# A convolution, sparse-attention and mixture-of-experts trunk on one core: two VectorE splits moved, fillers cut, the output stored in quarters

## The chip, the core and the metric

The kernel runs on one core of a Trainium2 chip. The core has five engines with instruction queues of their own: TensorE (PE, with its weight loads as PEld), VectorE (DVE), ScalarE (ACT), GpSimd (POOL) and SyncE (SP, which here only issues DMA transfers). They meet at semaphores. The metric is the device time of one execution in microseconds (us). Before the change three timed runs gave 906.83, 907.7 and 908.81; the median is 907.7.

## The reference

The input `x` is 256 tokens of 1024 float32 channels. Two layers follow, each with a mixture of experts behind it:

```python
h = x
h = h + conformer_conv(rmsnorm(h, a_norm), ...)     # u = h @ w_in; a * sigmoid(b); 31-tap depthwise
                                                    # convolution; rmsnorm; silu; @ w_out
h = h + moe_ffn(rmsnorm(h, ffn_norm[0]), ...)
shared = nsa_shared_kv(h, ...)                      # keys and values of three branches
h = h + nsa_attention(rmsnorm(h, b_norm), ..., shared)   # 16 heads, 4 key/value groups; a compressed,
                                                    # a selected and a window branch, gated and summed
h = h + moe_ffn(rmsnorm(h, ffn_norm[1]), ...)
```

`moe_ffn` has 16 experts in 4 groups. Each token takes the best group by the sum of its two highest scores, and in it the two best experts; `(silu(h @ w1) * (h @ w3)) @ w2` of width 512 is summed by normalised gates. The output is `h`, 256 x 1024 float32.

## The kernel before

**Stages.** `build` runs four blocks one after the other, with a barrier between them: `conv_phase`, `moe_phase` for layer 0, `att_phase`, `moe_phase` for layer 1. A last block waits for the output (`s_end`). The residual `h` stays in on-chip memory as two chunks of 128 tokens, `M.h[:, c]`.

**Weights as a stream.** All large weights come in 220 chunks of 1 MB (128 x 2048 float32), numbered through the kernel (class `Stream`): 12 for the convolution, 96 for layer 0's experts, 16 for attention (from `ATT0` = 108), 96 for layer 1's experts. Products work on float32 values cut into two parts: ACT rounds a chunk to `hi` (`split_hi`, L219), DVE forms `lo = raw - hi` (`split_lo`, L225), and PE takes three products a block (`mm3`, L169 to L171). There are 6 raw buffers (`RAWS`) and 3 of each part (`PARTS`). `split_hi` waits for the landed chunk and for PE to be done with the part buffer; `split_lo` waits for its `hi`. SP (`load_after`) waits for chunk n's `lo` and then loads chunk n + 6, strictly in order. Each engine's order of work is written out by hand, so a split stands at a fixed place in DVE's queue.

**Convolution.** Three of the eight channel groups (`DVE_CONV` = 0, 2, 7) get their 31 taps on DVE, one instruction a tap (L605), summed up in L610; five get theirs on PE. ACT squares each group (L523), PE sums the squares (L745), ACT takes the root (L553) and DVE the reciprocal (L652). From it `z` (L657), silu (L557), the parts of y (L559, L663) and the output product (L785) follow. The splits of chunks 8, 9 and 10 stand between DVE's last taps. Ahead of the reciprocal stands `wg_lo`, a small subtraction (L649) for a later stage.

**Routing.** At the start of `moe_phase` PE turns `h` (16 transposes, `turn_pe`, L306), ACT and DVE scale four pieces each into `hT` (L1230, L1270), PE multiplies them by the router's weights (L1193), DVE copies the sums (L1276), PE adds them up (L1199), and ACT takes the sigmoid (L1235), for which its table is loaded ahead with a dummy (L1232). A chain of small DVE instructions picks the groups.

**Fillers.** `keep_clock` (L315) issues small matmuls (128 x 128, bf16) whose output nobody reads. They stand in PE's queue in front of the next product. The routing has 16 of them between the transposes and the router's products, the entry to attention 30 between the transposes and the first projection.

**Attention.** At the entry PE turns `h`; ACT and DVE form `HK` and `HQ`, two scaled copies of the turned `h` in two parts (`low_parts`, L1904). PE projects keys, values and queries. Query half b is evicted by ACT and DVE (`take_q`), squared by ACT (L1787), reduced by DVE (`q_ms`, L1953), rooted by ACT (L1791) and rescaled by DVE (`scale_q`). Then 16 items run as a pipeline, one a step s: PE's scores of item s (L1571, L1574), DVE's maximum (`highest`, L2019), ACT's exponentials (L1851), PE's turn (L1588) and DVE's and ACT's copies, PE's values (L1607), and DVE's `combine` of item s - 4. Steps 2, 5, 9, 11, 12 and 14 have extra work of the compressed branch and of the output projection. `next_split(n)` is DVE's split of chunk `ATT0` + n + 3; `next_split(10)`, chunk `ATT0` + 13, stands ahead of `q_ms(1)`, and its weights are used in the output projection at the end of the stage.

**Output.** At the end of layer 1's experts DVE adds four pieces of 128 x 512 to `h` in the order `SCATTER` = (chunk 0, left), (1, left), (0, right), (1, right) (L1081), each with a step of the semaphore `res`. SP stores chunk 0 when `res` is 3 and chunk 1 when it is 4. A second set of stores in `body` runs only where a group has more than 128 tokens.

Of the kernel before, what the change touches and what calls it, by code (L numbers as in the profile page):

```python
# [13 lines left out]
P = 128  # L14
SEQ = 256
TC = SEQ // P
D = 1024
KC = D // P
# [16 lines left out]
RAWS, PARTS = 6, 3  # L35
# [275 lines left out]
def keep_clock(pe, M, bank, times):  # L311


    for _ in range(times):
        pe.matmul(M.ps[:, bank, 0:P], M.identb[:], M.identb[:], start=True, stop=True)  # L315
# [16 lines left out]
STEP_TAPS = 9  # L332
# [11 lines left out]
def conv_phase(nc, M, T, sem, old, st):  # L344
# [55 lines left out]
    with nc.Block() as block:  # L400
# [165 lines left out]
        def _(dve):  # L566
# [66 lines left out]
            for c in range(KC):  # L633
# [5 lines left out]
                else:  # L639
# [2 lines left out]
                    taps(ready(c, STEP_TAPS))  # L642
                    if c > KC - PARTS:
                        st.split_lo(dve, c + PARTS - 1)
            taps(STEP_TAPS)
            st.split_lo(dve, KC + PARTS - 1)
            taps(len(todo))
            dve.wait_ge(s_smallh, 1)
            v.tensor_tensor(M.wg[1][:], WG, M.wg[0][:], ALU.subtract).then_inc(s_smalll, 1)  # L649
            dve.wait_ge(s_cev, len(PE_CONV))  # L650
            dve.wait_ge(s_sd, 1)
            v.reciprocal(RSTD[:, 1], RSTD[:, 1]).then_inc(s_rs, 1)  # L652
# [429 lines left out]
    return n_over  # L1082


def store(sp, M, out, c):
    sp.dma_start(out[0][0, c * P:(c + 1) * P, :], M.h[:, c]).then_inc(out[1], 16)


def moe_phase(nc, M, T, sem, old, layer, st, base, again, out):
# [4 lines left out]
    s = X.s  # L1094
# [39 lines left out]
    with nc.Block() as block:  # L1134
        @block.sync
        def _(sp):
# [2 lines left out]
            n = sp.value_load(M.ovf[0:1, 0:1], min_val=0, max_val=1)  # L1139
            g = sp.value_load(M.ovf[0:1, 1:2], min_val=0, max_val=EGROUPS - 1)  # L1140
            if out is not None:
                for c in range(TC):
                    sp.wait_ge(s.res, 3 + c)
                    store(sp, M, out, c)

            def load(i):
                w, e, x = O.order[i]
# [5 lines left out]
            def body():  # L1153
                if more:
                    for i in range(total, total + RAWS):
                        sp.wait_ge(st.landed[i % RAWS], 16 * (i // RAWS + 1))
                else:
                    sp.wait_ge(st.lo, total)
                for i in range(len(O.order)):
                    if i >= RAWS:  # L1160
                        sp.wait_ge(o_st.lo, i - RAWS + 1)
                    load(i)
                if more:
                    sp.wait_ge(o_st.lo, len(O.order))
                    for i in range(total, total + RAWS):
                        src = st.chunks[i]
                        dst = M.raw[:, i % RAWS, :].rearrange("p (k f) -> p k f", k=src.shape[1])
                        sp.dma_start(dst, src).then_inc(again, 16)
                    sp.wait_ge(again, 16 * RAWS)
                if out is not None:  # L1170
                    sp.wait_ge(O.s.res, 4)
                    for c in range(TC):
                        sp.wait_ge(out[1], 16 * (TC + c))
                        store(sp, M, out, c)
                    sp.wait_ge(out[1], 16 * 2 * TC)

            when(sp, n, body)

# [5 lines left out]
        def _(pe):  # L1184
            B = M.ps[:, RANKS, :]
            for b in range(4):
                turn_pe(pe, M, b, M.h).then_inc(s_turned, 1)
            keep_clock(pe, M, SPARE, 16)
            for i in range(KC):
                k = 4 * (i % 2) + i // 2  # L1190
                pe.wait_ge(s_hTa if k < 4 else s_hTd, i // 2 + 1)
# [182 lines left out]
KV_GAIN, Q_GAIN = 2, 3  # L1374
ITEMS = TC * 2 * HPG
X1_STEP, X2_STEP, X3_STEP, KC0_STEP, KC1_STEP, X4_STEP = 2, 5, 9, 11, 12, 14
T0, O0 = 4, 6


# [5 lines left out]
def att_phase(nc, M, T, sem, old, st):  # L1385
# [41 lines left out]
    with nc.Block() as block:  # L1427
# [24 lines left out]
        def _(pe):  # L1452
            B = M.ps

            for b in range(4):
                turn_pe(pe, M, b, M.h).then_inc(S["h_turned"], 1)
            keep_clock(pe, M, 4, 30)

            def project(n, c, x, w, src, bank):
                for k in range(4):  # L1460
# [432 lines left out]
        def _(dve):  # L1893
# [25 lines left out]
            def next_split(n):  # L1919
                st.split_lo(dve, ATT0 + n + PARTS)  # L1920
# [87 lines left out]
            next_split(9)  # L2008
            take_turned_q(0)
            take_q(1, 5)  # L2010
            next_split(10)
            q_ms(1)

            def highest(i):
# [60 lines left out]
            for s in range(1, ITEMS + 4):  # L2075
# [10 lines left out]
                    next_split(11)  # L2086
                if 0 <= s - 4:
                    combine(s - 4)
                if s == X2_STEP:
                    compressed_max()  # L2090
                if s == X3_STEP:
# [34 lines left out]
def build(nc, T, out):  # L2126
    T = dict(T, scratch=nc.dram_tensor("scratch", [KC, P, TAPS - 1 + SEQ], F32, kind="Internal").ap())
    with ExitStack() as ctx:
# [30 lines left out]
        with nc.Block() as block:  # L2159
            @block.sync  # L2160
            def _(sp):
                sp.wait_ge(s_end, 16 * TC)

            @block.gpsimd
            def _(pool):
                own[0].clear(pool)
# [24 lines left out]
```

## Time and profile before

| | us |
|---|---|
| timed runs, median of three | 907.7 |
| the profiled execution's own time | 911.8 |
| its span, first to last instruction | 910.0 |
| PE busy | 865.6 (95%) |
| DVE busy | 736.5 (81%) |
| ACT busy | 574.0 (63%) |

The profiled execution took 1.8 us beside its span and 4.1 more than the median. In the profile the convolution runs to about 125 us, layer 0's experts to about 423, attention to about 608, layer 1's experts to the end. Each row of a timeline has a start, a duration (from the first start to the last end where several instructions are merged, with their count behind an x), the engine, the source line, the operation and its tiles. In brackets stands the idle time of that engine just before and what ended it. A row of the page's engines has busy time, its share of the span and the instructions; a costly group has its count, then busy time and the mean of one in ns, then the engine's idle time just before these instructions and what ended most of it. A stretch has its length, the busy time of each engine in it with the instructions that touch it, the granted clock of TensorE (1.00 is full speed), the share of the DMA engines that is busy, and GB/s.

### The profile page before, as it was taken

The page shows a single profiled execution, that of the slowest core. Times are in us where ns is not written, and L with a number is a line of the kernel's source. Part 1 is how long each engine was busy: PE and PEld are TensorE (multiplying, and loading weights), DVE is VectorE, ACT ScalarE, POOL GpSimd, SP SyncE. Part 2 cuts the span into 40 slices and gives each one's busy share as a digit, 9 for nine tenths or more (in the row PEclk, how much of TensorE's full clock was granted, in tenths as well). Part 3 has the DMA queues.
Part 4 walks back from the last instruction along what each step waited for, and adds up shares of the span by engine and source line. Part 5 has one row for each costly group of instructions (what it writes and reads, how often), then busy time and mean ns, then how long its engine had stood idle before and what let it go on. Part 6 is the DMA issues. An engine that isn't in the chain of part 4 may idle for free. (4 is left out here: it accounts for less than half of the span.)

```text
span 910.0 us, 11995 instructions
## 1 busy us (share of the span) xinstructions
PE 865.6 (95%) x4818; PEld 722.0 (79%) x4818; DVE 736.5 (81%) x793; ACT 574.0 (63%) x553; POOL 13.2 (1%) x41
## 2 busy tenths in 40 slices
PE   5999789999999999997999898899999999999997
PEld 5987577888888888886888788777888888888885
DVE  3989679889989989994766766769888988988984
ACT  4334556777777777764536733357777777777771
POOL 5000000000000000000000000000000000000000
PEclk7999999999999999998998998999999999999999
DMA  7966244999999999993565200141999999999971
GB/s 228 309 205 173 105 139 144 365 380 358 388 370 376 374 389 374 360 392 116 162 213 188 89 2 1 35 151 55 360 375 366 379 372 393 352 388 374 367 283 49
DMA packets 109826, 238.86 MB, mean 262 GB/s; under 512 B 6651, under 2 KB 19101, under 8 KB 109763
## 3 DMA queue, kind: packets, MB, share of 16 engines
q1 hardware_dynamic: 109648, 237.82, 73.1%
q8 instruction: 43, 0.70, 0.3%
q10 hardware_dynamic: 114, 0.18, 0.1%
q14 instruction: 21, 0.16, 0.1%
HBM read 235.15 MB, written 1.78 MB: 260 GB/s over the span
## 5 line engine op out<-in xcount | busy, mean ns | idle before, releaser
L225 DVE TENSOR_TENSOR lo<-raw,hi 128x2048 fp32r<-128x2048 f32 x216 | 493.7, 2290 | 82.2 <-ACT hi L219 81.7
L219 ACT CAST hi<-raw 128x2048 fp32r<-128x2048 f32 x216 | 413.3, 1914 | 165.5 <-PE ps L171 110.6
L169 PE MATMUL ps<-hi,moe_xg_hi 128*128 128x512 f32 x512 | 202.7, 396 | 0.4 <-DVE lo L225 0.4
L171 PE MATMUL ps<-hi,moe_xg_lo 128*128 128x512 f32 x512 | 199.9, 390 | 0.0
L170 PE MATMUL ps<-lo,moe_xg_hi 128*128 128x512 f32 x512 | 199.6, 390 | 0.0
L171 PEld LDWEIGHTS ps<-hi,moe_xg_lo 128*128 128x128 f32 x512 | 96.2, 188 | 20.4
L169 PEld LDWEIGHTS ps<-hi,moe_xg_hi 128*128 128x128 f32 x512 | 96.2, 188 | 20.1 <-DVE lo L225 1.3
L170 PEld LDWEIGHTS ps<-lo,moe_xg_hi 128*128 128x128 f32 x512 | 96.3, 188 | 19.1
L947 PE MATMUL ps<-hi,moe_gut_lo 128*128 128x512 f32 x256 | 81.5, 389 | 0.0
L947 PE MATMUL ps<-hi,moe_gut_hi 128*128 128x512 f32 x256 | 81.4, 389 | 0.0
L947 PE MATMUL ps<-lo,moe_gut_hi 128*128 128x512 f32 x256 | 81.4, 389 | 0.0
L947 PEld LDWEIGHTS ps<-hi,moe_gut_hi 128*128 128x128 f32 x256 | 48.1, 188 | 10.0
L947 PEld LDWEIGHTS ps<-hi,moe_gut_lo 128*128 128x128 f32 x256 | 48.1, 188 | 9.9
L947 PEld LDWEIGHTS ps<-lo,moe_gut_hi 128*128 128x128 f32 x256 | 48.1, 188 | 9.9
L169 PE MATMUL ps<-conv_hnT_hi,hi 128*128 128x256 f32 x128 | 37.1, 290 | 3.7 <-DVE conv_hnT_lo L580 2.9
L1851 ACT ACTIVATE att_arena<-ps,att_arena 128x256 f32<-128x256 f32 (+1 forms) x64 | 21.7, 423 | 24.3 <-DVE att_arena L2019 24.3
L170 PE MATMUL ps<-conv_hnT_lo,hi 128*128 128x256 f32 x128 | 36.5, 285 | 0.0
L171 PE MATMUL ps<-conv_hnT_hi,lo 128*128 128x256 f32 x128 | 36.5, 285 | 0.0
L605 DVE SCALAR_TENSOR_TENSOR conv_arena<-conv_arena 128x256 f32<-128x256 f32 x87 | 35.7, 480 | 0.0
L169 PEld LDWEIGHTS ps<-conv_hnT_hi,hi 128*128 128x128 f32 x128 | 24.7, 193 | 4.8 <-DVE conv_hnT_lo L580 3.1
L1607 PE MATMUL ps<-att_arena 128*128 128x65 f32 x192 | 25.3, 285 | 2.7 <-DVE att_arena L2034 2.7
L1607 PEld LDWEIGHTS ps<-att_arena 128*128 128x128 f32 x192 | 24.8, 205 | 3.4 <-issue 2.2
(328 smaller groups left out, 1046.2 us busy)
## 6 DMA issues: line engine op xcount, KB each, us to landing
raw<-in_moe_w SPq DMA_DIRECT2D x192, 1024.0 KB, 7.3
raw<-in_a_w_in SPq DMA_DIRECT2D x8, 1024.0 KB, 9.5
raw<-in_w_kv SPq DMA_DIRECT2D x6, 1024.0 KB, 7.2
raw<-in_a_w_out SPq DMA_DIRECT2D x4, 1024.0 KB, 9.2
raw<-in_b_w_in SPq DMA_DIRECT2D x4, 1024.0 KB, 5.2
raw<-in_b_w_out SPq DMA_DIRECT2D x4, 1024.0 KB, 5.1
conv_arena<-scratch SPq DMA_DIRECT2D x15, 142.0 KB, 3.0
h<-in_x SPq DMA_DIRECT2D x2, 512.0 KB, 6.8
```

The costliest lines, as they stand in the source:

```text
L169: pe.matmul(out, x[0], w[0], start=start, stop=False)
L170: pe.matmul(out, x[0], w[1], start=False, stop=False)
L171: return pe.matmul(out, x[1], w[0], start=False, stop=stop)
L219: self.nc.scalar.copy(self.M.hi[:, n % PARTS], self.M.raw[:, n % RAWS]).then_inc(self.hi, self.counted(n))
L225: eng.tensor_tensor(self.M.lo[:, x], self.M.raw[:, n % RAWS], self.M.hi[:, x], ALU.subtract).then_inc(self.lo, self.counted(n))
L605: ins = v.scalar_tensor_tensor(acc, u, w, acc, ALU.mult, ALU.add)
L947: mm = pe.matmul(M.ps[:, Y_BANK + n, :], M.gut[a][:, e % 2, 2 * x + k], w[b][:, k, n * BANK:(n + 1) * BANK], start=(first and x == 0 and k ...
L1607: mm = pe.matmul(out[:, g2, b], ptb[:, i % 2, g2, x * P:(x + 1) * P], val[:, kc, b, 2 * a + g2], start=(g2 == 0 and x == 0), stop=(g2 == 1 ...
L1851: a.activation(pb[:, i % 3, g2, b * SEQ:b * SEQ + nk], scores_bank(i, g2)[:, b, 0:nk], ACT.Exp, bias=nm[:, i, x:x + 1]).then_inc(S["exp"], 1)
```

## The change

Five edits:

1. In the convolution the split of chunk 10 (`KC + PARTS - 1`), which stood 9 taps into the last channel group on DVE, moves behind all taps and behind the small subtraction, ahead of the reciprocal.
2. In the routing (both layers) 8 fillers stand in place of 16.
3. At the entry to attention 4 fillers stand in place of 30.
4. In attention `next_split(10)` moves from ahead of `q_ms(1)` into step 8 of the loop, behind `combine(4)`.
5. The output is stored in four pieces of 128 x 512, each when `res` has reached its number, in place of two of 128 x 1024. The waits for the end count four stores.

```diff
@@ conv_phase, vector
-            taps(STEP_TAPS)
-            st.split_lo(dve, KC + PARTS - 1)
             taps(len(todo))
             dve.wait_ge(s_smallh, 1)
             v.tensor_tensor(M.wg[1][:], WG, M.wg[0][:], ALU.subtract).then_inc(s_smalll, 1)
+            st.split_lo(dve, KC + PARTS - 1)
             dve.wait_ge(s_cev, len(PE_CONV))
             dve.wait_ge(s_sd, 1)
             v.reciprocal(RSTD[:, 1], RSTD[:, 1]).then_inc(s_rs, 1)
@@ store
-def store(sp, M, out, c):
-    sp.dma_start(out[0][0, c * P:(c + 1) * P, :], M.h[:, c]).then_inc(out[1], 16)
+def store(sp, M, out, i):
+    c, half = SCATTER[i]
+    hs = slice(half * 512, (half + 1) * 512)
+    sp.dma_start(out[0][0, c * P:(c + 1) * P, hs], M.h[:, c, hs]).then_inc(out[1], 16)
@@ moe_phase, sync
             if out is not None:
-                for c in range(TC):
-                    sp.wait_ge(s.res, 3 + c)
-                    store(sp, M, out, c)
+                for i in range(len(SCATTER)):
+                    sp.wait_ge(s.res, i + 1)
+                    store(sp, M, out, i)
@@ moe_phase, tensor
-            keep_clock(pe, M, SPARE, 16)
+            keep_clock(pe, M, SPARE, 8)
@@ att_phase
+LATE_SPLIT = 8
@@ att_phase, tensor
-            keep_clock(pe, M, 4, 30)
+            keep_clock(pe, M, 4, 4)
@@ att_phase, vector
             take_q(1, 5)
-            next_split(10)
             q_ms(1)
...
                 if 0 <= s - 4:
                     combine(s - 4)
+                if s == LATE_SPLIT:
+                    next_split(10)
                 if s == X2_STEP:
                     compressed_max()
@@ build, last block, sync
-                sp.wait_ge(s_end, 16 * TC)
+                sp.wait_ge(s_end, 16 * len(SCATTER))
```

## Rows read from the trace of the kernel before

**Rows 1.** The page: busy time by engine, and a group with its releaser.

```profile
PE 865.6 (95%) x4818; PEld 722.0 (79%) x4818; DVE 736.5 (81%) x793; ACT 574.0 (63%) x553; POOL 13.2 (1%) x41
...
L219 ACT CAST hi<-raw 128x2048 fp32r<-128x2048 f32 x216 | 413.3, 1914 | 165.5 <-PE ps L171 110.6
```

**Rows 2.** Timeline of DVE and ACT, end of the convolution.

```profile
87.74 2.29 DVE L225 TENSOR_TENSOR lo<-raw,hi 128x2048 fp32r<-128x2048 f32 x1
...
95.55 0.55 DVE L649 TENSOR_TENSOR wg_lo<-conv_arena,wg_hi 128x384 fp32r<-128x384 f32 x1
...
97.74 0.47 ACT L553 ACTIVATE conv_arena<-ps,conv_arena 128x256 f32<-128x256 f32 x1 [0.85 <-PE ps L745]
...
98.31 1.75 DVE L652 RECIPROCAL conv_arena<-conv_arena 128x256 f32<-128x256 f32 x1 [2.21 <-ACT conv_arena L553]
```

**Rows 3.** Timeline of PE and ACT, routing of layer 0.

```profile
126.94 1.06 PE L315 MATMUL ps<-identb 128*128 128x128 bf16 x16
...
127.93 1.12 PE L1193 MATMUL ps<-moe_hT,rw 128*32 128x256 f32 x16
...
128.32 1.28 ACT L1232 ACT_TABLE_LOAD   x1
...
130.08 0.44 ACT L1235 ACTIVATE moe_small<-ps,stat 128x16 f32<-128x16 f32 x2 [0.27 <-PE ps L1199]
```

**Rows 4.** Timeline of PE and DVE, entry to attention.

```profile
426.67 2.72 PE L306 MATMUL ps<-ident,h 128*128 128x128 f32 x12 [2.20 <-issue]
...
428.02 3.22 DVE L1904 SCALAR_TENSOR_TENSOR att_HK_lo<-ps,gcol,att_HK_hi 128x256 fp32r<-128x256 f32 x8
...
429.19 3.40 PE L315 MATMUL ps<-identb 128*128 128x128 bf16 x30
...
432.09 2.29 DVE L225 TENSOR_TENSOR lo<-raw,hi 128x2048 fp32r<-128x2048 f32 x1 [0.84 <-ACT hi L219]
...
432.35 0.56 PE L169 MATMUL ps<-hi,att_HK_hi 128*128 128x512 f32 x1
```

**Rows 5.** Stretches of attention: us, busy time by engine, granted clock, DMA share, GB/s.

```profile
432.50:433.00 0.50, 0.50 (x4) 0.41 (x4) 0.50 (x1) 0.50 (x3) 0.00 (x0) 0.98 0.15 53
...
511.00:511.50 0.50, 0.50 (x6) 0.12 (x2) 0.50 (x1) 0.00 (x0) 0.00 (x0) 0.52 0.00 0
```

**Rows 6.** Waits of PE, 440 to 486: us in total, times, longest.

```profile
PE ps L1515 <- PE ps L1515: 0.4, 1, 0.4
```

**Rows 7.** Timeline of DVE, ACT and PE, entry to the loop over items.

```profile
503.37 2.28 DVE L225 TENSOR_TENSOR lo<-raw,hi 128x2048 fp32r<-128x2048 f32 x1
...
503.54 1.06 ACT L1787 ACTIVATE att_arena<-att_arena 128x1024 f32<-128x1024 f32 x1
...
506.29 0.39 PE L1574 MATMUL ps<-causal,identb 128*128 128x256 bf16 x2
...
506.90 1.22 DVE L2019 TENSOR_REDUCE att_arena<-ps 128x4 f32<-128x1024 f32 x1
...
508.94 1.57 ACT L1851 ACTIVATE att_arena<-ps,att_arena 128x256 f32<-128x256 f32 x4
...
510.56 0.51 PE L1571 MATMUL ps<-att_kT_hi,att_HK_hi 64*128 64x512 f32 x2 [2.53 <-ACT att_arena L1851]
```

**Rows 8.** Timeline of PE and DVE in the loop, around step 8.

```profile
521.19 1.90 PE L1607 MATMUL ps<-att_arena 128*128 128x65 f32 x16
...
547.73 2.88 PE L1607 MATMUL ps<-att_arena 128*128 128x65 f32 x16 [2.03 <-DVE att_arena L2034]
...
552.19 0.69 DVE L2019 TENSOR_REDUCE att_arena<-ps 128x4 f32<-128x512 f32 x1 [2.11 <-PE ps L1574]
```

**Rows 9.** Timeline of DVE and SP, end of the kernel.

```profile
903.43 2.47 DVE L1081 TENSOR_TENSOR h<-h,ps 128x512 f32<-128x512 f32 x4
...
905.33 0.96 SPq L1086 DMA_DIRECT2D out<-h  x2
```

**Rows 10.** The stores, line 1086: time from issue to landing.

```profile
DMA to landing us min/median/max: 2.7/3.2/3.7
```

More of the change, by code:

```diff
@@ L1171, in body @@
                     sp.wait_ge(O.s.res, 4)
[L1172 to L1175, printed above, removed]
+                    for i in range(len(SCATTER)):
+                        sp.wait_ge(out[1], 16 * (len(SCATTER) + i))
+                        store(sp, M, out, i)
+                    sp.wait_ge(out[1], 16 * 2 * len(SCATTER))
             when(sp, n, body)
```

## The prediction

> **What bounds the kernel now.** First the page's busy times: TensorE (PE) is busy for 95% of the span [rows 1], so an edit pays only where PE, or the chain that PE waits for, stands still. Then the timeline around each place that the diff touches, engine by engine, with the waits in brackets: they show what ended last there. The chain at the end and the transfers' landing times come last. In the two expert stages the splits wait for PE, not for a transfer: ACT's idle time before its 216 is ended by products [rows 1]. So whatever is won ahead of them is handed on as a plain shift to the end. The five edits stand in five different stages, so their gains add.
>
> **1. Convolution: the split of chunk 10 behind the taps.** Now DVE does the split (2.29 us, from 87.74) between the taps of the last channel. The taps close just before the small subtraction at 95.55, ACT's root follows at 97.74 and DVE's reciprocal at 98.31, for which DVE stood idle 2.21 us [rows 2]. Without the split the taps close 2.2 us earlier (2.29 less the 0.09 by which DVE's instructions overlap), the square, sum and root behind them follow, and the root is done at 98.21 - 2.2 = 96.0. The split now stands behind the subtraction, which ends at 96.10 - 2.2 = 93.9, and lasts to 96.15: it lies in the idle time and holds up the reciprocal by about 0.1. Term: 2.1 us. That idle time is the cover; if it were gone, the 2.29 would come back in front of the reciprocal and the gain would be 0. So the ends are 0 and 2.2; I take 2.1, as both durations are rows of this very place. PE needs chunk 10 only in the third quarter of the output product. SP queues the loads in order, so chunk 16's load leaves some 6 us later; the next one waits for a split at 110 anyway, and chunk 16 is first used in the experts.
>
> **2. Routing: 16 fillers to 8, in both layers.** The 16 fillers run from 126.94 to 127.93, 62 ns each, and the router products wait in line behind them [rows 3]. Eight fewer would start these 0.5 us earlier. But they need all eight pieces of hT, whose last is ready near 128.3 (ACT starts its next job, the table load, at 128.32), and behind that come two of the 16 products (70 ns each) and their way out, so the last ends near 128.7, an estimate, instead of 129.05: 0.35. Next in line is ACT: from its table load and a dummy behind it, it falls idle 0.27 before the scores at 130.08, so it can follow by 0.27, or a little more where a score need not wait for the dummy's end. Term 0.3 a layer, and 0.6 for the two, which have the same pattern. Ends: 0 (ACT's table load decides) and 1.0 (2 x 0.5).
>
> **3. Entry to attention: 30 fillers to 4.** PE's 12 remaining transposes start at 426.67 after a stall, the 30 fillers follow at 429.19 and the first product at 432.35 [rows 4]. A filler takes 3.40 / 30 = 113 ns here against 62 in the routing, so TensorE runs at the lower level (1.2 GHz); the granted clock is 0.98 from 432.5 on, full level (2.4 GHz) [rows 5]. The operands are there: DVE's eight HK_lo pieces start at 428.02, 0.40 apart. With 4 fillers products start at 429.19 + 0.45 = 429.65. Up to 432.5 they run at half speed, 0.45 us each (twice the 0.227 between products in step), so about 6.2 are done when the clock rises, against none now: 6.2 x 0.227 = 1.4 us. The second chunk's split ends at 432.09 + 2.29 = 434.4; the 24 products on the first end near 436.5, so there is no new wait. From 440 to 486 PE waits once, 0.4 us for itself [rows 6]. DVE's and ACT's evictions in between wait for PE and follow it. Term 1.4. Upper end 26 x 0.113 = 2.9, if the clock were already full; below, the gain is nothing where 12 products run at the low level (12 x 0.227 = 2.7, the head start), and negative beyond: the slower rival.
>
> **4. Attention: the split of chunk 13 from ahead of q_ms(1) to step 8.** Taken out at 503.37 it frees 2.2 us of DVE, but not all counts. The reduction that it held up needs ACT's square, done at 503.54 + 1.06 = 504.60, so it moves from 505.57 to 504.6. ACT's root, table load and first exponentials, now at 508.94, come 0.95 earlier, and PE's next scores too, at 510.56 after 2.53 idle. DVE's own chain gains little: its first maximum (506.90) needs PE's scores of 506.29 to 506.7, so it moves by 0.17, and so do the rescaling of q, the gates and the second maximum behind it [rows 7]. In this profile PE's idle time is followed by a fall of the granted clock at 511.0 to 0.52 [rows 5]. With 1.6 idle instead of 2.5 that fall may stay away, and turned q would come about 1.2 earlier; with the clock full in both, only 0.2.
>
> Put back at step 8, the split stands in front of the ninth maximum, where DVE now idles 2.11 us until 552.19, as PE's scores are late [rows 8]. 2.28 into 2.11 costs 0.1. But that cover exists because the values at 547.73 took 2.88 us at the low clock, against 1.90 for the same work at 521.19. At full clock the cover shrinks by about 1.4 (0.98, and 0.4 of the scores behind it), the maximum comes 1.5 late, and after some 0.4 of slack PE's turn behind it 1.05. So the edit gives 1.1 with this profile's clock, and 0.2 - 1.05 = -0.9 with no low stretch at either place. I take 0.3 for the timed runs, between the two: they are 4.1 us faster than the profiled one, so the profile's low stretches may be more than theirs. Chunk 19's load also leaves some 46 us later, but is first used in the second expert stage, 60 us on.
>
> The clock page of the Trainium skill ("TensorE: Matmul & The Clock Gate", What's actually happening) says that one kernel has a different number of slow matmuls from run to run. No run here shows it yet; by that rule the two falls need not recur, and the edit would lie nearer to -0.9.
>
> **5. Output in quarters.** Four additions to h run from 903.43 to 905.90; SP issues the two halves at 905.33 and 905.93 [rows 9], which land 2.7 and 3.7 us after issue [rows 10], at 908.0 and 909.6. The span closes 0.4 later. The second lands 1.6 after the first, so a half's bytes take up to 1.6 and a quarter's up to 0.8, behind a latency of at least 1.1. Quarters leave at about 904.15, 904.75, 905.35 and 905.95, SP's issue (0.36) fitting between. In a row at 0.8 the last lands at 904.15 + 1.1 + 4 x 0.8 = 908.45 (gain 1.15); with 0.65 a quarter and no queue at 908.0 (gain 1.6). Term 1.3; the lower end is 0, if the last quarter needs 3.7 as the last half did.
>
> "DMA: Bandwidth & Descriptors" of the Trainium skill (Rules for kernel authors) speaks against quarters: coalesce, 1 MiB or more per transfer. Its fit in "Anatomy of one DMA", 2.0 us and the bytes at 436 GB/s, would have the last quarter land after 2.6, an estimate by that page: gain 1.05, and 5.5 for the sum below. The faster half's 2.7 is under the 3.2 that the fit gives for it, so the sum stays with the rows.
>
> **The sum.** With the profile's own clock: 2.1 + 0.6 + 1.4 + 1.1 + 1.3 = 6.5 from its 911.8 (span 910.0 and 1.8 around it), 905.3. The timed runs have a median of 907.7, 4.1 below. For them 2.1 + 0.6 + 1.4 + 0.3 + 1.3 = 5.7, so 902.0.
>
> **Rivals.**
> (a) The moved split costs what step 4's full-clock case says: -0.9 instead of 0.3, so 903.2. For it: DVE's cover at step 8 is PE's slowness. Against it: PE idles 2.03 just before 547.73, waiting for DVE, and that wait stays.
> (b) The 1.4 of the entry to attention is lost behind it, on a DVE chain: 903.4. For it: DVE's next chain (HQ_lo, split) starts from its own work, not from PE. Against it: each split there is done 4 us or more before PE takes it.
> (c) The first edit doesn't do what it says, since the split's end and not the root releases the reciprocal by more than 0.1, or another wait takes the taps' place: up to 2.1 lost, 904.1. For it: 96.15 and 96.0 are close. Against it: each duration is a row.
> (d) Slower: at the entry to attention the clock stays low, as products come with waits for operands, where fillers have none. Each product at the low level costs 0.227 more; the head start is 2.7 and the other terms together 4.3, so it decides from (2.7 + 4.3) / 0.227 = 31 products, some 14 us at the low level. Over both first chunks, 48 products, it costs 10.9 - 2.7 = 8.2: 907.7 - 4.3 + 8.2 = 911.6. For it: transposes ran from 426.67 with no rise before 432.5. Against it: PE is as busy with products as with fillers, and does more per instruction.
>
> **Chances.** Forecast 0.62; (a) 0.15; (b) 0.08; (c) 0.10; (d) 0.05. A measurement can tell about 0.2%, 1.8 us, from no change. Forecast, (a), (b) and (c) lie below 905.9, save for tails where two come together: faster 0.87, same 0.08, slower 0.05. The forecast's own range is 899.9 to 904.1 (terms 3 and 4 between their inner ends, 1 us of spread as in the runs before); with (a) to (c) 899.2 to 905.2.
>
> **What would show it.** Right: the reciprocal directly behind the split near 96.2; the scores of each routing 0.3 earlier behind the table load; six or so slow products after four fillers; the first exponentials 0.9 earlier against the gate products; four stores, the last landing about 1.3 earlier against the last addition. Wrong: DVE idle still 2 us before the reciprocal; a low clock for more than 12 products at the entry to attention; a long wait of PE for the ninth maximum; a last quarter that lands 3 us or more after issue.

## The result, and the profile after

The changed kernel takes 904.8 us (median of 20 runs, 901.2 to 912.1) against 908.0 for the kernel before (20 runs, 906.0 to 909.1). The medians are 3.2 apart. The ratio over all these runs is 0.9972, with a 95% interval of 0.9960 to 0.9983, so 2.5 us less (1.5 to 3.6); that figure is used from here on. The forecast was 5.7 less. The time lies above the forecast's own range (899.9 to 904.1) and at the upper end of the range with rivals (a) to (c). The profiled execution took 905.9 us, with a span of 904.1, where that of before had 911.8 and 910.0. The runs also spread more, and the spread goes with the granted clock that each run shows: 0.987 in the run of 901.2 us, 0.973 in that of 912.1.

Cut at instructions that both kernels have, the two profiled spans differ as follows (us). Two of the differences are the clock's and not the change's: the profile of before had a low stretch from 483.5 to 490.5 which the second trace of the same kernel (s10) has not, and the traces differ in how long the clock is low in the first 30 us.

| stretch | before | after |
|---|---|---|
| convolution, first DVE job to the reciprocal | 89.0 | 88.0 |
| reciprocal to the first expert stage | 26.9 | 26.9 |
| first expert stage, routing included | 298.7 | 298.8 |
| entry to attention, to the first eviction of products | 19.8 | 17.6 |
| to the last eviction of q | 59.1 | 55.9 |
| to the first exponential | 6.2 | 5.3 |
| loop and the rest of attention | 99.8 | 99.7 |
| second expert stage, routing included, to the last addition's end | 297.2 | 297.2 |
| from there to the span's end | 4.1 | 5.5 |

**Convolution.** The timeline of DVE and ACT after, where [rows 2] showed 2.21 us of idle time in front of the reciprocal:

```profile
94.56 0.55 DVE L647 TENSOR_TENSOR wg_lo<-conv_arena,wg_hi 128x384 fp32r<-128x384 f32 x1
95.03 2.29 DVE L225 TENSOR_TENSOR lo<-raw,hi 128x2048 fp32r<-128x2048 f32 x1
...
96.76 0.48 ACT L553 ACTIVATE conv_arena<-ps,conv_arena 128x256 f32<-128x256 f32 x1 [0.85 <-PE ps L744]
...
97.33 1.75 DVE L651 RECIPROCAL conv_arena<-conv_arena 128x256 f32<-128x256 f32 x1
```

The idle time is gone: the reciprocal follows the split directly, 0.09 behind the root's end (97.24). From the start of PE's last tap products to the reciprocal it was 9.07 and is 6.88.

**Routing of layer 0.** The timeline of PE and ACT, against [rows 3]:

```profile
125.97 0.61 PE L315 MATMUL ps<-identb 128*128 128x128 bf16 x8
126.51 1.56 PE L1194 MATMUL ps<-moe_hT,rw 128*32 128x256 f32 x16
...
127.35 1.28 ACT L1233 ACT_TABLE_LOAD   x1
...
129.11 0.44 ACT L1236 ACTIVATE moe_small<-ps,stat 128x16 f32<-128x16 f32 x2 [0.26 <-PE ps L1200]
```

The 16 router products start 0.45 earlier against their stage's start, and take 1.56 instead of 1.12: they wait for hT among themselves. The last pieces of hT come from ACT and DVE, 3.14 and 3.20 behind the stage's start in both kernels (DVE's four, before):

```profile
126.71 1.66 DVE L1270 TENSOR_SCALAR moe_hT<-ps,gcol 128x256 f32<-128x256 f32 x4
```

The last product ends 3.88 behind the stage's start before and 3.87 after, and the scores come 4.91 behind the stage's start in both kernels (125.17 to 130.08, 124.20 to 129.11). Edit 2 wins nothing here.

**Entry to attention.** PE and DVE after, against [rows 4]:

```profile
422.99 1.50 PE L306 MATMUL ps<-ident,h 128*128 128x128 f32 x12 [3.25 <-PEq L1135]
426.01 0.60 PE L306 MATMUL ps<-ident,h 128*128 128x128 f32 x4 [1.52 <-issue]
426.45 0.39 PE L315 MATMUL ps<-identb 128*128 128x128 bf16 x4
...
427.17 3.22 DVE L1906 SCALAR_TENSOR_TENSOR att_HK_lo<-ps,gcol,att_HK_hi 128x256 fp32r<-128x256 f32 x8
...
427.79 0.47 PE L169 MATMUL ps<-hi,att_HK_hi 128*128 128x512 f32 x1 [0.96 <-DVE att_HK_lo L1906]
```

The stage's first transpose is called PE's restart below. Two things are new. PE's break without any releaser ("issue") stood behind the 4th transpose before and stands behind the 12th now. And the first product waits 0.96 for DVE, whose HK_lo came behind a split that ends at 427.25. Restart to first product is 4.80 instead of 8.50.

**Entry to the loop.** ACT and PE after, against [rows 7]:

```profile
501.78 1.57 ACT L1853 ACTIVATE att_arena<-ps,att_arena 128x256 f32<-128x256 f32 x4
...
503.40 0.50 PE L1573 MATMUL ps<-att_kT_hi,att_HK_hi 64*128 64x512 f32 x2 [1.61 <-ACT att_arena L1853]
```

PE's wait is 1.61 instead of 2.53, as forecast, and the clock, which fell to 0.52 there in [rows 5], stays full behind it:

```profile
503.50:504.00 0.50, 0.50 (x6) 0.39 (x6) 0.50 (x1) 0.00 (x0) 0.00 (x0) 1.00 0.00 0
```

**Step 8**, DVE, against [rows 8]:

```profile
543.70 0.48 DVE L2035 SCALAR_TENSOR_TENSOR att_arena<-ps,att_arena 128x64 f32<-128x64 f32 x2
544.10 2.28 DVE L225 TENSOR_TENSOR lo<-raw,hi 128x2048 fp32r<-128x2048 f32 x1
546.29 0.68 DVE L2020 TENSOR_REDUCE att_arena<-ps 128x4 f32<-128x512 f32 x1
```

The moved split fills the old idle time exactly; in this execution, too, the clock was low there (544.2 to 547.6).

**The stores.** DVE and SP at the end, with the second store alone on the last line, and then the rows of the stores' line (duration of an issue in ns, min/median/max; first and last start), against [rows 9, 10]:

```profile
896.19 2.47 DVE L1080 TENSOR_TENSOR h<-h,ps 128x512 f32<-128x512 f32 x4
...
896.90 2.92 SPq L1087 DMA_DIRECT2D out<-h  x4
...
897.50 1.11 SPq L1087 DMA_DIRECT2D out<-h  x1
```

```profile
L1087 SPq DMA_DIRECT2D out<-h x4: 368/556/1115, 896.9 to 899.4; - x4
...
DMA to landing us min/median/max: 2.5/3.0/4.4
```

The second issue held SP for 1.11 us instead of 0.36, so the third left at 898.65 instead of 898.10 and the fourth at 899.36, 0.70 behind the last addition. That last quarter then took 4.4 to land. The first one, by itself:

```profile
L1087 SPq DMA_DIRECT2D out<-h x1: 368/368/368, 896.9 to 896.9; - x1
...
DMA to landing us min/median/max: 2.9/2.9/2.9
```

From the last addition to the span's end it is 5.48 now and was 4.09.

### The profile page after: what moved, and what is told of

It reads as the page before. It is cut to its first block and busy times, and to the rows that moved or that the text cites. A ratio compares the mean times of both kernels' runs of the same rounds, so it can differ in the third digit from the quotient of the medians.

```text
span 904.1 us, 11913 instructions
## 1 busy us (share of the span) xinstructions
PE 858.9 (95%) x4776; PEld 714.0 (79%) x4776; DVE 735.8 (81%) x793; ACT 573.8 (63%) x553; POOL 13.3 (1%) x41
```

## The experiments

Each kernel was timed beside the kernel before on the same chip, in 6 to 12 runs; s1 to s5 had one chip, which no later run had. No run has the number 2. "E1" to "E5" are the five edits. Microseconds in the table are the ratio's distance from 1 times 907.7.

| run | edits in it | median | ratio, 95% interval | us |
|---|---|---|---|---|
| s1 | E1 | 906.0 | 0.9991, 0.9978 to 1.0004 | -0.8 |
| s3 | E3 | 906.8 | 1.0001, 0.9986 to 1.0016 | +0.1 |
| s4 | E4 | 908.0 | 1.0008, 0.9998 to 1.0019 | +0.7 |
| s5 | E5 | 908.7 | 1.0012, 1.0000 to 1.0024 | +1.1 |
| s6 | E1 to E4 | 903.5 | 0.9955, 0.9938 to 0.9972 | -4.1 |
| s7 | E2 | 905.6 | 0.9974, 0.9960 to 0.9987 | -2.4 |
| s8 | all but E3 | 904.6 | 0.9970, 0.9950 to 0.9989 | -2.7 |
| s9 | all but E4 | 904.5 | 0.9956, 0.9942 to 0.9969 | -4.0 |
| s10 | none | 907.9 | 0.9997, 0.9986 to 1.0008 | -0.3 |
| s11 | no routing filler | 905.1 | 0.9966, 0.9951 to 0.9982 | -3.1 |
| s12 | E1, E2 | 904.1 | 0.9962, 0.9946 to 0.9978 | -3.4 |
| s13 | E1, E2, two queues | 904.2 | 0.9967, 0.9948 to 0.9986 | -3.0 |
| s14 | 16 early fillers out | 904.3 | 0.9961, 0.9947 to 0.9974 | -3.5 |
| s15 | E1, no routing filler, two queues | 904.0 | 0.9958, 0.9942 to 0.9974 | -3.8 |
| s16 | s15 and E3 | 903.1 | 0.9949, 0.9933 to 0.9965 | -4.6 |
| s17 | all but E2 | 904.8 | 0.9960, 0.9944 to 0.9976 | -3.6 |
| s18 | E1, no routing filler, E3 | 902.7 | 0.9939, 0.9924 to 0.9953 | -5.5 |
| s19 | E1, E3 | 903.4 | 0.9950, 0.9937 to 0.9964 | -4.5 |

### Single edits

The first theory was that the loss lies in the quarters and the routing; the rivals were the late split and the clock. Each of s1, s3, s4 and s5 is the kernel before with one edit of the diff.

> The kernel before with the first edit alone: the split of chunk 10 behind the taps of the convolution. All three theories price it alike, at 2.1 us (from PE's last tap products to DVE's reciprocal 9.07 before, 6.88 in the profile of the changed kernel): a median 2.1 below the kernel before, 1.6 to 2.6, a ratio of 0.9977. If it comes out under 1.2, the forecast's missing 3.2 us lie here at least in part.

Measured 0.8 less. The trace has the gain in its place (86.9 from the first DVE job to the reciprocal). All twelve traces with this edit have 85.1 to 88.0 there, mean 86.4; all eight without it 86.7 to 90.5, mean 88.8. So the rows say 2.4, and the median of this run alone shows a third of it. Its trace gives 1.6 back behind the reciprocal, 28.5 to the first expert stage instead of 26.9: the granted clock is low there from 101.1 to 104.5. That stretch is 28.3 to 28.5 in six of the twenty traces, four with the edit and two without it, and 26.8 to 26.9 in the others, so it is not the edit's. Whether it explains the median is not shown.

> The kernel before with the third edit alone: 4 fillers instead of 30 at the entry to attention. Stores theory (the loss lies in the quarters and the routing): 1.4 to 2.2 us faster, the 1.4 of the forecast and the 2.2 of the changed kernel's profile, with a spread of the runs like that of the kernel before (3 us). Clock theory (fewer fillers leave more low stretches of the clock in attention, and the median loses what the head start wins): 0 to 0.5 faster, and a spread of 8 us or more, as the changed kernel has (901 to 912).

Measured no gain, with runs from 905.1 to 911.5, against 0.5 expected at most by the clock theory and 1.4 by the other. The entry's timeline of PE in this kernel:

```profile
425.08 0.69 PE L306 MATMUL ps<-ident,h 128*128 128x128 f32 x4 [3.43 <-PEq L1134]
427.92 2.72 PE L306 MATMUL ps<-ident,h 128*128 128x128 f32 x12 [2.15 <-issue]
430.43 0.63 PE L315 MATMUL ps<-identb 128*128 128x128 bf16 x4
430.82 0.77 PE L169 MATMUL ps<-hi,att_HK_hi 128*128 128x512 f32 x1
```

The break stands behind the 4th transpose, as before, so it is not this edit that moved it. The first product comes 5.74 behind the restart, where step 3 had 5.8. From the restart to the first eviction of products it is 17.7 instead of 19.8, so the trace has a gain at the entry that the median does not show.

> The kernel before with the fourth edit alone: the split of chunk 13 at step 8. Stores theory: 0.3 us faster (0 to 1.1), since the ninth maximum stood 2.11 and 2.12 behind the values of the step before in both profiles. Late-split theory (rival (a)): 0.9 slower. Clock theory: near 0, with a wider spread than the kernel before.

Measured 0.7 more (0.2 less to 1.7 more), nearer to rival (a), but the interval also holds no effect.

> The kernel before with the fifth edit alone: the output in quarters. From the last addition's end to the span's end the profiles show 4.10 us with halves and 5.44 with quarters. Stores theory: 1.3 us slower (0.7 to 1.8), with the second store's issue at some 1.1 us and the last landing over 4 us after its issue. Late-split and clock theories: the 5.44 was one execution's accident, and quarters are 1.0 to 1.6 faster, as forecast.

Measured 1.1 more (0 to 2.2): the stores theory. Its trace has a second issue of 1.41 us.

### One edit out, and the routing by itself

> The changed kernel with its output in halves again, so the first four edits. Stores theory: the quarters cost 1.1 in the timed runs alone, so this is 1.1 faster than the changed kernel, 3.7 below the kernel before (2.7 to 4.7). Additive theory (each edit is worth in company what it is worth alone): -0.8, -0.1, +0.6 and 0 from the means of the single runs make 0.3 below the kernel before. Forecast: 4.4 below it.

Measured 4.1 less than the kernel before, 1.5 less than the changed kernel: the quarters cost in company about what they cost alone, though the two intervals overlap. The additive theory (0.3) fails.

> The kernel before with the second edit alone: 8 fillers instead of 16 in both routings. Operand theory (the last router products wait for the last pieces of hT, whatever stands ahead of them): 0, and from the start of the first expert stage to the entry to attention 298.7 to 299.0 us in the profile, as in the six profiles so far. Forecast: 0.6 faster, 298.4.

```diff
-            keep_clock(pe, M, SPARE, 16)
+            keep_clock(pe, M, SPARE, 8)
```

Measured 2.4 less, and both theories fail: the stage is 298.8, as the operand theory says, and still the time falls four times as far as the forecast's 0.6. The gain is 290 us further on. PE at the entry to attention in this kernel, with 30 fillers there:

```profile
425.47 2.79 PE L306 MATMUL ps<-ident,h 128*128 128x128 f32 x12 [3.25 <-PEq L1134]
428.65 1.01 PE L306 MATMUL ps<-ident,h 128*128 128x128 f32 x4 [0.39 <-issue]
429.46 2.64 PE L315 MATMUL ps<-identb 128*128 128x128 bf16 x30
431.91 0.48 PE L169 MATMUL ps<-hi,att_HK_hi 128*128 128x512 f32 x1
```

The break has moved from behind the 4th transpose to behind the 12th: by eight matmuls, the number that left the program ahead of it. So PE does eight more transposes before it stands still, and the first product comes 6.44 behind the restart instead of 8.50.

> The changed kernel with 30 fillers at the entry to attention again. Stage theory (the entry's 2.1 us from 19.7 to 17.6 are the gain of edit 3 in every execution): 2.1 slower than the changed kernel, 0.5 below the kernel before. Clock theory (4 fillers save 2.1 in some executions and cost more in others, so that edit 3 alone made 0.1): the same median as the changed kernel within 1 us, with a spread of some 4 us in place of 11 and no run at 0.976 or lower.

> The changed kernel with the split of chunk 13 back ahead of the second q_ms. Late-split theory: the edit costs 0.6, as alone, so this is 0.6 faster than the changed kernel. Forecast: 0.3 slower. Clock theory: the first exponentials are 0.93 later against the gate products in every profile, and a low stretch of the clock follows them again at the loop's entry, 1 us slower than the changed kernel.

s8: 2.7 less, as much as the changed kernel, so the entry's fillers are worth about nothing once edit 2 is in; but its runs (900.4 to 911.7) spread as widely as the changed kernel's, so 4 fillers are not what makes the spread. s9: 4.0 less, so the late split costs 1.5 in this comparison (the intervals overlap). Its trace has a low clock from 0.8 us behind the first exponentials (501.9 to 508.7), as the clock theory said, and yet the time went the other way.

### What the routing edit does

> The kernel before once more, with not one instruction changed. Every theory: 0, within what the sampling of 12 executions leaves (their spread is 4 us and their standard deviation 1.1, so 0.4 either way). If it stands 1 us or more from the other runs of the kernel before, then differences between kernels of that size, such as the 2.0 of the routing edit alone, are no proof of an effect.

Measured 0.3 less, within the sampling: a difference like the routing's 2.4 is an effect.

> The kernel before with no filler at all in the two routings (16 before, 8 in the change). Operand theory (the products wait for hT, so the fillers stand beside that wait; the 2.0 us of the routing edit alone came from the drawing of the clock's low stretches in eight executions): 0 to 0.5 faster, first expert stage to the entry to attention again 298.7 to 299.0. Routing theory (the 2.0 us are the fillers' own price, 0.25 each): 4 us faster. If the clock fell in the routing for want of fillers, the stage would be over 300.

Measured 3.1 less with the stage again at 299.0; the fillers have no price where they stand, and the 4 us of the routing theory are missed too. In this trace the 16 transposes run without a break. The number of instructions ahead of the break would explain both, and the next run tests it by taking 16 instructions out of PE's program at a place where PE is idle anyway:

> The kernel before with 16 of the 60 fillers at PE's very start taken out (44 left); behind them PE stands idle for 5.58 us in the kernel before, so they are hidden. The routings keep their 16 fillers each. Fetch theory (at the entry to attention PE runs out of instructions at a fixed place of its program, behind 4 transposes with the old count, 12 with 8 instructions fewer, 20 with 16 fewer, and goes on some 2.8 us after its restart): the break of 2.2 us behind the fourth transpose is gone, restart to first product 5 to 6.5 us instead of 8.4 to 8.5, and the time 2 to 3 us below the kernel before, as with no fillers in the routing. Routing theory (the routing fillers' own price): 0, and the break stays behind the fourth transpose.

```diff
             pe.wait_ge(s_pool, 3)
-            keep_clock(pe, M, 5, 60)
+            keep_clock(pe, M, 5, 44)
```

Measured 3.5 less, with both routings untouched. Its timeline of PE at the entry:

```profile
422.92 3.64 PE L306 MATMUL ps<-ident,h 128*128 128x128 f32 x16 [3.19 <-PEq L1134]
426.36 2.76 PE L315 MATMUL ps<-identb 128*128 128x128 bf16 x30
428.93 0.47 PE L169 MATMUL ps<-hi,att_HK_hi 128*128 128x512 f32 x1
```

That settles it: edit 2 pays through the place of the break. From restart to the first eviction it is 17.2 here against 19.5 (the table below), 2.3 of the 3.5. The DMA rows agree that this break is PE waiting for its program. In the trace before, in the stretch 424.25 to 424.50, between restart (423.85) and resumption (426.67), one packet of instructions arrives:

```profile
q8 instruction: 1, 0.02, 23.2%
```

and after it is at 423.25 to 423.50, between 422.99 and 426.01:

```profile
q8 instruction: 1, 0.02, 32.7%
```

The views do not say for which engine a packet is. But one packet of 16 KB starts 0.3 to 0.9 us behind the restart in every trace, and wherever the break falls, PE goes on 1.3 to 1.5 us behind that packet's end, 2.65 to 3.2 us after its restart (15 traces that have it). In the three traces with 30 fillers and no break (s11, s14, s15) the 21st matmul starts 1.5 to 2.2 us behind the packet's end. "Runtime: NRT & Kernel Launch" of the Trainium skill (Instruction fetch mechanics) says that instructions are prefetched in sequence and that a taken branch to a place outside the fetched pages stalls until its page is there. The traces agree as far as they go: of the stages that begin with 16 transposes, only the one behind the first expert stage, which ends with a jump over its overflow body, has the break, and the ones behind the convolution and behind attention have none. That the jump is the cause was not tried. Stops of 0.3 to 1.5 us that end in "issue" also stand among PE's tap products at 88.7 to 90.2 in four traces (s1, s12, s14, s17), with no restart there; what sets those stays open.

From PE's restart to attention's first eviction, the means of all 20 traces by the break's place:

| | behind 4 transposes | behind 12 | none |
|---|---|---|---|
| 30 fillers | 19.5 (5 traces) | 17.7 (4) | 16.6 (3) |
| 4 fillers | 18.2 (3) | 17.5 (3) | 17.1 (2) |

Edit 3 is worth 1.3 alone and 0.2 beside edit 2, by these means; within a cell the traces differ by 0.2 to 2.7, so the 0.2 is no more than nothing. The two overlap: with few fillers, the first product waits for DVE's HK_lo.

> The changed kernel with 16 fillers in the routings again, so edits 1, 3, 4 and 5 alone. Fetch theory (edit 2 wins 2.4 by moving the break of PE's instruction supply, the other four edits nearly cancel): 0.3 below the kernel before (1.5 below to 0.9 above), break of 2 us behind the fourth transpose again. Forecast's account (edit 2 is worth 0.6 and the others carry the gain): 0.6 slower than the changed kernel, 2.0 below the kernel before.

Measured 3.6 less, 1.1 less than the changed kernel: my account that the whole gain was edit 2's fell, and so did the forecast's. By the table, edit 3 works at full worth without edit 2: the two are substitutes.

> Edits 1 and 3 alone (split of chunk 10 behind the taps, 4 fillers at the entry to attention; routing, late split and stores as before). Overlap theory (edits 2 and 3 shorten the same stretch, from PE's restart to attention's first eviction: means 19.5 with neither, 18.1 with edit 3, 17.7 with edit 2, 17.5 with both): edit 3 keeps its 1.4 where edit 2 is missing, so with 1.1 to 2.2 for the split this is 2.5 to 3.6 below the kernel before, and the traces show the break behind the fourth transpose. Additive from the single runs (-0.8 and -0.1): 0.9 below.

Measured 4.5 less (3.3 to 5.7), more than the upper end expected, which lies in the interval; the 0.9 of the single runs does not. So overlap, not addition of the single runs. The trace has the break behind the 4th transpose (2.42 us) and the loop at 98.0.

### Sums, and the stores on two queues

> The first two edits alone (split of chunk 10 behind the taps, 8 fillers in the routing). From the leave-one-out kernels: the changed kernel's 2.6 less what the entry (+0.1), the late split (+0.7) and the quarters (+1.2) cost makes 4.6 below the kernel before. From the single edits (-0.8 and -1.9): 2.7. From the stages of the profiles (2.1 to 2.6 between the start of the convolution and the reciprocal, 0.1 in the routing): 2.4. Profile: reciprocal 86.7 behind the convolution's first DVE job (85.7 to 88.0 with the edit so far, 88.3 to 90.5 without).

Measured 3.4 less (2.0 to 4.9): the interval holds all three sums, and the reciprocal comes 86.1 behind the first DVE job.

> The first two edits, and the output in quarters of which ACT's queue issues the second and the fourth, SP's the first and the third. Issue theory (quarters lose since the second issue on SP holds it 1.1 to 1.4 us, which makes the third and fourth late): every issue at 0.4, the last quarter issued within 0.1 of the last addition, and the span ends 3.3 behind that addition's end, against 3.9 to 4.4 with halves: 0.8 faster than the first two edits alone. Transfer theory (the 16 DMA engines take twice the packets, of 2 KB instead of 4): the issues are prompt, but the last quarter lands 4 us or more after its issue, and nothing is won.

```diff
+                for i in range(0, len(SCATTER), 2):     # SP
+                    sp.wait_ge(s.res, i + 1)
+                    store(sp, M, out, i)
...
+                for i in range(1, len(SCATTER), 2):     # ACT
+                    act.wait_ge(s.res, i + 1)
+                    store(act, M, out, i)
```

The rows of the stores' line in s13:

```profile
L1087 SPq DMA_DIRECT2D out<-h x2: 368/605/842, 894.2 to 895.4; - x2
L1087 ACTq DMA_DIRECT2D out<-h x2: 356/370/384, 894.8 to 896.0; - x2
...
DMA to landing us min/median/max: 2.6/3.0/3.3
```

SP's second issue still takes 0.84, but the last quarter, on ACT's queue, leaves 0.03 behind the last addition and lands 3.3 later. From the last addition to the span's end, all traces: halves 3.9 to 4.4 (12 traces, mean 4.1); quarters on SP 3.8, 4.3, 5.5, 5.6 and 5.6 (mean 5.0), with a second issue of 0.92 to 1.41 in each; quarters on two queues 3.7, 3.7 and 3.8. So the issue theory holds in part: the last quarter leaves on time and lands sooner, but SP's second issue is still long (0.81 to 0.96 in the three traces, though ACT's stands between SP's two), and the end comes 3.7 and not 3.3 behind the last addition. The time does not show the 0.4: s13 is 0.4 behind s12.

> The first edit, no filler in the routings, and quarters on two queues; entry and late split as before. Fetch theory: break at the entry to attention gone as with no fillers in the routing (3.1), the first edit's 1 to 2.5 and some 0.3 from the two queues: 4.5 to 5.9 below the kernel before. If gains do not add: 3 to 3.5, like the split and eight fillers.

> The kernel of the run before this one, with 4 fillers instead of 30 at the entry to attention. Operand theory (with few fillers the first product waits for DVE's HK_lo, which starts 4.2 us behind the restart in the changed kernel): restart to first product 4.8, at most 0.3 to 1.2 less than with 30 fillers, and the time within 1 us of that kernel. Forecast's step 3: 1.4 faster.

> The edits that won: split of chunk 10 behind the taps, no filler in the routings, 4 fillers at the entry to attention; output in halves and split of chunk 13 as before. From a least-squares fit of the runs so far (split -1.1, break out of the way -3.3, entry -0.6): 5.0 below the kernel before (4.0 to 6.0). If two queues beat halves by the 0.3 of the profile (3.66 and 4.03 from the last addition to the span's end), this is 0.3 slower than the kernel with two queues, which was 4.6 below.

s15: 3.8 less, at the border of not adding. s16: 4.6 less, within 1 us of s15, as the operand theory says. s18 is the best of all, 5.5 us under the kernel before and about 3 under the changed one: the split behind the taps, no fillers in the routing, 4 at the entry, output in halves, split of chunk 13 where it was. With halves it is 0.9 faster than s16, which has two queues, where the expectation had it 0.3 slower.

A least-squares fit gives each edit one number, such that their sums come closest to the nineteen ratios, each weighted by its interval. Taking out 16 fillers ahead of the break and the two queues have a term each, and so has the overlap of edit 3 with edit 2 or with the 16 fillers. It gives E1 -1.9, E2 -2.0, E3 -1.9, overlap +1.5, E4 +0.5, E5 +0.7, 16 fillers out -3.3, and quarters on two queues +1.1 against halves, with standard errors of 0.4 to 0.6. They add up to -3.1, where the changed kernel shows -2.5. Three runs fit badly: s3 is 2.0 above it and s1 1.1, both in the first group of runs, and s17 is 1.1 below. Whether that is the drawing of the clock in 12 executions or the chip, which only that first group had, stays open. So does the +1.1 of two queues, where the traces have a gain of 0.4.

## Why the prediction was wrong, by its own steps

**Step 5, the quarters, failed, and is the largest part.** Forecast 1.3 won; the traces lose 0.8 (from the last addition to the span's end a mean of 4.98 against 4.14), the single run 1.1, the pair of s6 and the changed kernel 1.5. Two clauses failed. The first is "SP's issue (0.36) fitting between": the second issue takes 0.92 to 1.41, so the last quarter leaves 0.39 to 0.76 behind the last addition. The second is the landing, a latency of 1.1 and 0.8 for the bytes. The first quarter, which has no other store ahead of it, lands 2.55 to 3.18 after its issue (five traces), no sooner than the first half (2.64 to 2.75, twelve traces). So halving the bytes did not shorten the landing, and the 1.6 between the landings of two halves could not be read as the price of a half's bytes. The last quarter lands 3.03 to 4.53 after its issue, in three of five traces 4.4 to 4.5; what holds it up in those is not shown. The forecast needed an end 2.8 behind the last addition. Of the 2.2 that it came later, the late issue is 0.6 and the landing the rest: with prompt issues, on two queues, the end still comes 3.7 to 3.8 behind. The lower end stood at 0, "if the last quarter needs 3.7 as the last half did": it took no delay of the issue into account, so the loss lay outside the range of the term. Nor does its 908.0 at the other end follow from its terms: 905.95 + 1.1 + 0.65 is 907.7. The rule to coalesce ("DMA: Bandwidth & Descriptors" of the Trainium skill, Rules for kernel authors) spoke against the edit, and the time agrees with it. The fit in "Anatomy of one DMA" of that page, which stands there for transfers that GpSimd issues while SP issues these, makes an estimate of 2.6 for a quarter, and the rows show 2.4 to 4.5.

**Step 2, the routing, had its mechanism wrong.** Forecast 0.6 from two routings; the rows show 0 there, since the products wait for hT in any case. The sum had that wait, with the last piece near 128.3 as the rows have it, but allowed only about 0.4 from there to the end of the last product, for two products and their way out. The rows show 0.68, from 3.20 to 3.88 behind the stage's start, and so the last product had no room to come earlier. What the edit does win, 1.8 in the entry's table and 2.0 in the fit, comes from the break of [rows 4], "2.20 <-issue", which step 3 took as "a stall" without asking what sets its place.

**So "the five edits stand in five different stages, so their gains add" failed.** Edits 2 and 3 act on the same stretch, though edit 2 is written 300 us ahead of it. Together they win 2.0 in the rows (19.5 to 17.5) and 2.4 in the fit; the forecast's 0.6 + 1.4 has the same sum by accident.

**Step 3, the entry, was right in its own terms**: restart to first product 5.74 in s3 where 5.8 was worked out, 1.3 won where 1.4 was forecast, as long as the break stands where [rows 4] have it. "The operands are there" failed in the changed kernel, where the first product waits 0.96 for HK_lo. Rival (d), a clock that stays low over the first chunks, shows in none of the traces; the longest low stretch there, 10 us, starts ahead of the restart, and with 4 fillers none runs on for more than 4.1 us behind the first product.

**Step 4, the late split: its readings mostly hold, its worth stays open.** The first exponentials come 0.93 earlier in each of the five traces with it, as forecast (0.95). The fall of the clock that the step hoped to keep away comes 0.5 to 3.1 us behind the first exponentials in 13 of the 15 traces without the edit, and in none of the five with it ahead of the maximum of the compressed scores (L2045). From the last eviction of q to that maximum it is 27.9 to 28.0 with the edit, 28.9 to 30.3 in those 13 traces and 28.1 in the two without the fall (s16, s18). So the edit wins 1.0 to 2.3 there where the clock falls without it, and 0.2 where it does not. Where the clock is full behind them, the stretch from the first exponentials to the sum of the compressed scores is 33.6 to 33.7 with the edit (3 traces) and 32.9 without (2): 0.75 is given back on DVE's chain, and 0.2 remains, the figure of the full-clock case. At step 8, the two steps from the eighth to the tenth maximum (counted from item 0) take 9.05 in ten of fifteen traces without the split, 10.65 in four, [rows 8] among them, and 12.2 in s12; with it 9.37 or 10.6. So the price is 0.3, not 1.05, in the usual case: DVE idles about 1 us there, and the slack behind takes most of the rest. The second trace of the kernel before (s10) shows the usual case, DVE's ninth maximum:

```profile
549.01 0.69 DVE L2019 TENSOR_REDUCE att_arena<-ps 128x4 f32<-128x512 f32 x1 [0.85 <-PE ps L1574]
```

From the last eviction of q to the end of attention the rows have 104.6 with the edit (five traces, 103.5 to 105.0) and 105.4 without (fourteen, 104.2 to 106.0; s12's 110.5 is left out): 0.8 won. The times have it the other way, +0.7 in the single run and +0.5 in the fit with 0.4 of uncertainty. Rows and times disagree in sign, so whether the forecast 0.3 came is open. Rival (a) names the price at step 8, but too high.

**Step 1, the split in the convolution, was right**: 2.1 forecast, 2.2 from the last tap products in the two profiles, 2.4 between the means, 1.9 in the fit. The single run's 0.8 stays below it.

Added up in the fit's numbers, the forecast's excess over -3.1 is 2.0 from step 5, 0.8 from step 4 and 0.2 from step 1, less 0.4 that steps 2 and 3 won beyond it. The 0.8 of step 4 is what the rows do not bear out.

## What to carry to other kernels

An idle stretch that ends in "issue", behind a restart, is a term of its own: ask how many instructions stand ahead of it, since an edit of that count, even where the engine is idle, can move it. When an output is cut into more stores, price each issue on its queue from a row of back-to-back issues of that form, and where there is none, let the bound go below nothing. Price its landing from a store that had no other ahead of it, not from the distance between two landings. Gains add only after asking, for each edit, in which stretch its first change of the timeline shows up, not in which one it is written.

## What was not expected of the hardware

A break of PE's instruction supply that is tied to a place in the program, not to a time or an operand: 16 matmuls removed in the first microseconds changed the time by 3.5 us (s14), 2.3 of them at a place 420 us later. Behind the restart, PE went on 1.3 to 1.5 us after the end of one packet of instructions in each of the 15 traces. Back-to-back stores of a quarter (128 rows of 2 KB) held SP's queue for 0.92 to 1.41 us at the second one, in all five traces, and those of a half (4 KB rows) never, in twelve (0.35 to 0.43); a quarter that lands with no other store ahead of it needs 2.55 to 3.18, a half 2.64 to 2.75. And one kernel's runs can spread over 11 us with its granted clock (0.973 to 0.987 in the changed one), where the kernel before spreads over 3 to 6; in the trace of s12 the loop took 104.3 instead of 98 to 99.8, with the clock low from 541.3 to 551.5 and from 572.0 to 582.3. What makes some kernels spread was not found.
